# Reordering VectorE's and ScalarE's work at stage borders of a twelve-stage transformer kernel, and halved output transfers

**Profiler page.** One profiled execution on the slowest core, in us unless ns is written; L12 is line 12 of the kernel. 1 busy time (PEld: TensorE's weight loads), 2 busy tenths in 40 slices (PEclk: granted clock), 3 DMA queues, 4 the chain that ended last, 5 costly groups with the idle time before them and its releaser, 6 DMA issues.

```text
span 2162.9 us, 27852 instructions
## 1 busy us (share of the span) xinstructions
PE 2143.1 (99%) x10882; PEld 1805.5 (83%) x10882; DVE 1314.5 (61%) x1826; ACT 1071.0 (50%) x1540; POOL 67.8 (3%) x107
## 2 busy tenths in 40 slices
PE   8999999999999999999999999999999999999998
PEld 7888999888888899988888888878888888878887
DVE  6556766555655677665565556685556556677554
ACT  6444554444444455444454446664445445655443
POOL 0000010000000001000000000010000000001000
PEclk9999999999999999999999999999999999999999
DMA  7766754766666574566666656337666665544663
GB/s 244 237 191 180 210 176 137 223 185 188 201 186 189 165 230 149 183 208 186 190 186 197 191 168 200 100 118 224 187 189 199 188 189 165 172 134 144 190 186 98
DMA packets 313654, 393.65 MB, mean 182 GB/s; under 512 B 17796, under 2 KB 272020, under 8 KB 313524
## 3 DMA queue, kind: packets, MB, share of 16 engines
q1 hardware_dynamic: 308832, 375.52, 57.6%
q0 software_dynamic: 4528, 16.29, 2.4%
q10 hardware_dynamic: 164, 0.06, 0.0%
HBM read 390.75 MB, written 1.05 MB: 181 GB/s over the span
## 4 chain that ended last, share of the span: by engine, by line
PE 94%; DVE 3%; ACT 1%; issue 1%; DMA 0%; POOL 0%; SPq 0%; POOLq 0%; DVEq 0%; ACTq 0%
PE bank L307 26%; PE bank L309 25%; PE bank L308 25%; PE bank L301 4%; PE bank L303 4%; PE bank L302 4%; PE bank L433 2%; DVE w_lo L291 1%; PE bank L446 1%; PE bank L1375 1%; ACT w_hi L284 1%; PE bank L909 1%; PE bank L1396 1%; DVE hidden L1796 0%; DVE xh L738 0%
## 5 line engine op out<-in xcount | busy, mean ns | idle before, releaser
L291 DVE TENSOR_TENSOR w_lo<-stage,w_hi 128x1024 fp32r<-128x1024 f32 x711 | 865.5, 1225 | 648.4 <-ACT w_hi L284 647.1
L284 ACT ACTIVATE w_hi<-stage 128x1024 fp32r<-128x1024 f32 x711 | 747.4, 1059 | 713.9 <-PE bank L309 567.8
L307 PE MATMUL bank<-w_hi,xt_hi 128*128 128x512 f32 x1760 | 700.2, 398 | 3.4 <-DVE scratch L1722 2.9
L309 PE MATMUL bank<-w_hi,xt_lo 128*128 128x512 f32 x1760 | 687.5, 391 | 0.0
L308 PE MATMUL bank<-w_lo,xt_hi 128*128 128x512 f32 x1760 | 686.4, 390 | 0.0
L307 PEld LDWEIGHTS bank<-w_hi,xt_hi 128*128 128x128 f32 x1760 | 331.0, 188 | 72.5 <-DVE scratch L1722 3.7
L309 PEld LDWEIGHTS bank<-w_hi,xt_lo 128*128 128x128 f32 x1760 | 330.6, 188 | 70.6
L308 PEld LDWEIGHTS bank<-w_lo,xt_hi 128*128 128x128 f32 x1760 | 331.5, 188 | 64.3
L307 PE MATMUL bank<-w_hi,mt_hi 128*128 128x512 f32 x768 | 304.1, 396 | 1.8 <-DVE mt_lo L506 1.8
L309 PE MATMUL bank<-w_hi,mt_lo 128*128 128x512 f32 x768 | 300.1, 391 | 0.0
L308 PE MATMUL bank<-w_lo,mt_hi 128*128 128x512 f32 x768 | 299.3, 390 | 0.0
(11 more groups left out here) (263 smaller groups left out, 1413.9 us busy)
## 6 DMA issues: line engine op xcount, KB each, us to landing
stage<-in_ffn_w SPq DMA_DIRECT2D x352, 256.0 KB, 3.3
stage<-in_ffn_w_in SPq DMA_DIRECT2D x352, 256.0 KB, 3.3
stage<-in_ffn_w SPq DMA_DIRECT2D x88, 512.0 KB, 3.7
stage<-in_ffn_w_out SPq DMA_DIRECT2D x88, 512.0 KB, 3.7
stage<-in_w_in SPq DMA_DIRECT2D x80, 512.0 KB, 4.2
stage<-in_mix_w_in SPq DMA_DIRECT2D x56, 512.0 KB, 4.2
stage<-in_w_out SPq DMA_DIRECT2D x16, 512.0 KB, 4.4
stage<-in_mix_w_out SPq DMA_DIRECT2D x16, 512.0 KB, 3.4
```

Of the source, the lines that this page charges most:

```text
L284: act.activation(w_hi[:, u % RING, :], stage[:, u % STAGED, :], ACT.Copy).then_inc(S["hi_ready"], 1)
L291: dve.tensor_tensor(w_lo[:, u % RING, :], stage[:, u % STAGED, :], f32(w_hi[:, u % RING, :]), ALU.subtract).then_inc(S["lo_ready"], 1)
L307: pe.matmul(o, m_hi, hi, start=first, stop=False)
L309: return pe.matmul(o, m_lo, hi, start=False, stop=last)
```

**Starting point.**

| | before |
|---|---|
| time, median of 3 | 2165.68 us (2165.36 to 2165.88) |
| profiled execution, its own time | 2165.18 us |
| its span in the profile | 2162.9 us |
| TensorE matmul busy | 2143.1 us (99%) |
| VectorE busy | 1314.5 us (61%) |
| ScalarE busy | 1071.0 us (50%) |
| GpSimd busy | 67.8 us (3%) |
| HBM | 181 GB/s over the span |
| granted TensorE clock | 1.0, full in all slices |

**Task.**

```python
def first_block(x, ...):                       # stages 0 to 5
    for l in range(2):
        x = layer_norm(ALPHA * x + 0.5 * swiglu(x, ffn1_w13[l], ffn1_w2[l]), ...)
        x = layer_norm(ALPHA * x + mixer(x, ...), ...)
        x = layer_norm(ALPHA * x + 0.5 * swiglu(x, ffn2_w13[l], ffn2_w2[l]), ...)

def second_block(x, ...):                      # stages 6 to 11
    for layer in range(2):
        h = swiglu_2(rms_norm(x, g[0]), ffn_w_in[layer, 0], ffn_w_out[layer, 0])
        x = x + 0.5 * rms_norm(h, g[1])
        h = token_mixer(rms_norm(x, g[2]), ...)
        x = x + rms_norm(h, g[3])
        h = swiglu_2(rms_norm(x, g[4]), ffn_w_in[layer, 1], ffn_w_out[layer, 1])
        x = x + 0.5 * rms_norm(h, g[5])

def swiglu_2(h, w_in, w_out):                  # hidden width 2816
    g, u = jnp.split(h @ w_in, 2, axis=-1)
    return (jax.nn.silu(g) * u) @ w_out

def token_mixer(h, ...):
    proj = h @ w_in                            # 8 attention heads of 64; 4 mLSTM heads of 128
    # attention on aq, ak, av; five-tap depthwise convolution and silu on (mq, mk);
    # mLSTM forward and backward on mq, mk, mv and the gates
    return jnp.concatenate([attn_out, mlstm_out], axis=-1) @ w_out
```

**Modification.** It has five parts. In a feed-forward stage ScalarE copies tile 1's last turned hidden values before it converts two weight units, and not after. At the start of a feed-forward stage that follows `mix2`, VectorE computes the variance before the rests up to unit 6. In `mix2`, at head 4, the third convolution input is made before two weight rests, and the fourth before the taps (3, 4) of the second pair. The last stage's final update of x is done in two halves. The output is written in four transfers of 128 x 512 instead of two of 128 x 1024.

```diff
@@ act_ffn
             act_silu(act, s, 1, STEPS - 1)
+            act_h(act, s, 1, STEPS - 1)
             hi_upto(act, b + n + 5)
-            act_h(act, s, 1, STEPS - 1)
             if s + 1 < len(STAGES):
                 hi_upto(act, b + n + 6)
                 act_xt(act, s + 1, 0)
@@ dve_ffn
                 dve_norm_start(dve, s - 1, 1)
+                if STAGES[s - 1] == "mix2":
+                    dve_norm_var(dve, s - 1, 1)
                 lo_upto(dve, b + 6)
-                dve_norm_var(dve, s - 1, 1)
+                if STAGES[s - 1] != "mix2":
+                    dve_norm_var(dve, s - 1, 1)
                 dve_norm_x(dve, s - 1, 1)
@@ x_at
-            return 4 * s + 2 * t + h + 1 if s < BLOCK2 else 4 * BLOCK2 + 2 * (s - BLOCK2) + t + 1
+            if s < BLOCK2:
+                return 4 * s + 2 * t + h + 1
+            return 4 * BLOCK2 + 2 * (s - BLOCK2) + (t if s + 1 < len(STAGES) else 2 * t + h) + 1
@@ dve_norm_x
-                dve.scalar_tensor_tensor(x[:, t, :], r[:, t, :], rstd[:, t:t + 1], x[:, t, :], ALU.mult, ALU.add)\
-                   .then_inc(S["x_ready"], 1)
+                w = D if s + 1 < len(STAGES) else D // 2
+                for c in range(0, D, w):
+                    dve.scalar_tensor_tensor(x[:, t, c:c + w], r[:, t, c:c + w], rstd[:, t:t + 1], x[:, t, c:c + w],
+                                             ALU.mult, ALU.add).then_inc(S["x_ready"], 1)
@@ dve_mix2
+                if h == 4:
+                    conv_in(2)
                 lo_upto(dve, base + units_by_head(h) + RING)
...
                 if h == 4:
-                    conv_in(2)
+                    conv_in(3)
                     conv_taps(1, (3, 4))
-                    conv_in(3)
@@ block.sync
             for t in range(NT):
-                sp.wait_ge(S["x_ready"], x_done(len(STAGES) - 1, t))
-                sp.dma_start(out[0, t * P:(t + 1) * P, :], x[:, t, :]).then_inc(S["x_out"], 16)
-            sp.wait_ge(S["x_out"], 32)
+                for h in range(2):
+                    c = slice(h * 512, (h + 1) * 512)
+                    sp.wait_ge(S["x_ready"], x_at(len(STAGES) - 1, t, h))
+                    sp.dma_start(out[0, t * P:(t + 1) * P, c], x[:, t, c]).then_inc(S["x_out"], 16)
+            sp.wait_ge(S["x_out"], 64)
```

**Effect.** Run time stayed within half a per cent, down by 0.41%.

The changed kernel takes 2157.22 us (median of 6 runs, 2156.80 to 2157.53) against 2165.78 us of the kernel before (median of 6, 2165.36 to 2166.32). The ratio is 0.9959, with a 95% interval of 0.9949 to 0.9969: 8.6 us faster, a gain that the interval separates from nothing, where 5.0 us had been forecast.

The account below looks back on a forecast made before the run. TensorE was taken to bound the kernel; gains of 2.9, 1.5, 0.7 and 0.2 us sum to 5.3, less 0.3 gives 5.0 us, to 2160.7 us, range 2159.0 to 2162.8.

Parts of the forecast that it names:

- two convolution inputs: In mix2, third input falls into VectorE's 1.77 us gap, fourth is ready before TensorE idles: all 2.9 us gained.
- the turned values: Seven feed-forward stage ends: ScalarE's copy goes before two weight conversions, removing low-part waits listed at 1.8 us: 1.5 us.
- the variance: Feed-forward start after mix2: reciprocal root hides under VectorE's 1.23 us weight rest; two such places: 0.7 us.
- the tail: After the last matmul: halved final update and half-size writes; first write some 0.6 us sooner, last 0.1 later: 0.2 us.
- TensorE bounds the kernel: Whole kernel: TensorE busy 2143.1 of 2162.9 us, named waits about 13 us; no matmul removed, so only waits and tail gain.
- the list of waits: TensorE's profiled waits, taken as stop sizes: 2.9 us for the fourth convolution input, 1.8 us for the turned low part.
- the room behind the transposes: Feed-forward stage ends: the turned copy, put first, should fit under 1.36 us of six matmuls at 0.227 us pitch.
- 0.3 us given back by later waits: Whole kernel: 0.3 us subtracted from the summed gains because the next wait takes it back.
- The way to a slower kernel: Seven stage ends: delayed weight conversions make ScalarE's next turned input late, 7 us, about 2167.5 us; slower by over 0.2%: 0.03.

Follow-up runs that it names:

- the four kernels: The kernel before with one edit each: turned copy first, 2162.42 us; convolution inputs moved, 2163.08; variance moved, 2164.48; turned copy behind a third conversion, 2172.28.

**Why the prediction was right in its mechanism and too small in its size.**

The kernel after is 8.6 us faster (2157.22 against 2165.78 us, ratio 0.9959, interval 0.9949 to 0.9969). The forecast was 5.0 us, 2160.7 us with a range of 2159.0 to 2162.8, so the time fell below the range. It was added up as 2.9 us for two convolution inputs, 1.5 for the turned values, 0.7 for the variance and 0.2 for the tail, less 0.3.

The main cause of the gain is that TensorE, which bounds the kernel, no longer stops at eleven places where it had stood for VectorE. From the 31st matmul to the last (the first thirty hang on the loading of x), the starts come 8.48 us sooner, all of it in steps at those places; the tail behind the last matmul gives 0.46 us more.

- **TensorE bounds the kernel, and the change can only win from its waits and the tail: right.** The changed kernel has the same 10882 matmuls, and VectorE and ScalarE are as busy as before (1314.2 and 1070.8 us).
- **The size of a stop was read from the list of waits: this step failed.** The forecast took 2.9, 1.8 and 0.7 us from that list and the timeline's idle times. The list counts a stop from the drawn end of the matmul, 0.39 us after its start, though the next one starts 0.23 us after it when nothing waits; that hides 0.16 us. The second matmul after a stop starts 0.31 to 0.34 us after the first and not 0.23 us, another 0.08 to 0.11 us. So a stop behind a 128x512 matmul costs some 0.26 us more than is listed. With ScalarE's copy of the turned values put behind one more weight conversion, the stops at the seven stage ends became longer: their listed waits grew from 1.8 to 8.4 us, and the starts came 6.59 us later, so the missing part did not grow with the stop. The prediction had the 0.227 us from start to start in hand and used it only for the room behind the transposes. The Trainium skill, "Perfetto Trace Analysis", section "Identifying the Most-Contended Engine", says that matmul busy time is no good measure of the distance to the roofline, because pipelined instructions look smaller in the trace. The trace agrees that busy time misleads, as it fell by 3.0 us with no matmul less; but here a matmul is drawn longer (0.39 us) than its spacing (0.23 us).
- **The turned values, 1.5 us of a listed 1.8: the largest miss.** With nothing changed but ScalarE's copy, put ahead of the two conversions, the kernel took 2162.42 us against 2166.02 us, 3.6 us less, and the starts gained 3.63 us. That it would fit under six matmuls was right: VectorE's rest of it is done 0.25 us before the seventh asks for it (1812.84 and 1813.09 us at the last of the seven places).
- **The convolution inputs, 2.9 us: right in every movement, short in size.** The third input went into VectorE's idle time and the fourth was ready before TensorE asked. Moved alone, they brought 3.61 us by the starts, 1.7 us at each place where 1.43 us of idle time was listed; the times (2163.08 against 2166.02 us) would also fit 2.9 us.
- **The variance, 0.7 us: half of what it is.** Alone it gained 1.49 us by the starts (2164.48 against 2166.02 us, an interval that reaches no change). In the kernel before, TensorE stopped both before the eight transposes and between their two halves. The first stop delayed their start by 0.50 us, of which 0.34 us are listed. The second is not listed at all: the fifth transpose starts 0.22 us after the fourth, where 0.11 us is usual, but the drawn end of the fourth (0.27 us) covers that. After each stop the next transpose comes another 0.06 us late. The forecast hid the reciprocal root under VectorE's weight rest; in the run it falls into VectorE's 0.6 us wait for ScalarE ahead of that rest.
- **The tail, 0.2 us: 0.46 us.** In the four kernels without the halved update and transfers the tail was 7.27 to 7.29 us, as before the change (7.28 us), and 6.82 us with them. The last write lands 2.0 us after its issue with 256 KB, and took 2.6 us with 512 KB, while its issue comes 0.1 us later. The Trainium skill, "DMA: Bandwidth & Descriptors", section "Anatomy of one DMA — SWDGE (gpsimd) path", fits a DMA that GpSimd issues as about 2.0 us and bytes over 436 GB/s, an estimated 3.2 us for 512 KB and 2.6 us for 256 KB. These writes, issued by SyncE, took 2.6 and 2.0 us: the trace agrees in the difference of 0.6 us and not in the sums.
- **0.3 us given back by later waits: there was none.** The three parts alone gain 8.73 us by the starts (3.63, 3.61 and 1.49), and together 8.48 us. The 0.25 us between lies outside the eleven steps, which come to 8.5 us alone as well as together. No new wait stands in TensorE's list after.
- **The way to a slower kernel, weight conversions that delay the next turned input: it did not happen, with next to no room left over.** The first turned half is copied 0.64 us after its transposes begin, both before and after (1819.71 to 1820.35 us, and 1814.48 to 1815.12 us). But in the kernel before ScalarE had stood idle for 1.76 us ahead of that copy, and in the kernel after its three conversions end just as the copy starts:

```profile
1820.35 0.60 ACT L742 ACTIVATE xt_hi<-bank 128x512 fp32r<-128x512 f32 x1 [1.76 <-PE bank L446]
```

```profile
1811.90 0.39 ACT L501 ACTIVATE mt_hi<-bank 128x256 fp32r<-128x256 f32 x1 [1.10 <-PE bank L433]
...
1812.18 2.94 ACT L284 ACTIVATE w_hi<-stage 128x1024 fp32r<-128x1024 f32 x3
...
1815.12 1.09 ACT L749 ACTIVATE xt_hi<-bank 128x512 fp32r<-128x512 f32 x2
```

It is the same at all seven stage ends: 1.75 to 1.76 us of idle time before, none after. At the place shown ScalarE waits 1.10 us ahead of the copy of the hidden values instead, and TensorE's gain takes most of the rest. The prediction had given this way little chance without working out the room, and that it just sufficed was luck.

The matmuls and the tail add up to 8.9 us, while the spans of the two profiled executions differ by 8.1 us. The remainder lies in the start: the second of TensorE's two waits for the loading of x let the transposes start 7.36 to 8.29 us after the start of the span in the six executions that were profiled, with nothing changed there. In the one of the kernel after it was the latest, 0.83 us later than in the one of the kernel before. The median times, 8.6 us apart, lie between the two.

**What to carry to other kernels.**

When an engine with pipelined instructions bounds a kernel, measure a stop from start to start and compare it with the spacing of undisturbed instructions. Many short waits are worth far more than their listed sum (1.8 us listed, 3.6 us real, at seven stops), long ones relatively little more (8.4 us listed, 10.2 us real, at the same seven), because what the list leaves out was the same amount for each stop. A stop shorter than what the drawn end covers is in no list. What feeds such an engine within a stage border should go first on the engines that also prepare distant work, and a short operation whose input is ready belongs into the gap before a waiting one. Work out first how much idle time that engine has ahead of its next urgent piece: here it was 1.76 us, and next to nothing of it was left.

**What was not expected of the hardware.**

After a stop the second 128x512 matmul starts 0.31 to 0.34 us after the first, and the ones behind it every 0.23 us, at the full granted clock: a stop costs 0.08 to 0.11 us beyond its own length. The weight loads show where it goes. In the kernel before, at a stage end:

```profile
1818.24 0.47 PE L307 MATMUL bank<-w_hi,mt_hi 128*128 128x512 f32 x1 [0.31 <-DVE mt_lo L506]
1818.32 0.19 PEld L308 LDWEIGHTS bank<-w_lo,mt_hi 128*128 128x128 f32 x1
1818.55 0.40 PE L308 MATMUL bank<-w_lo,mt_hi 128*128 128x512 f32 x1
1818.55 0.19 PEld L309 LDWEIGHTS bank<-w_hi,mt_lo 128*128 128x128 f32 x1
```

In an undisturbed row the load for the next matmul begins with the matmul ahead of it (1818.55 and 1818.55). Right after the stop it begins 0.08 us behind it, and the matmul follows its load by 0.23 us in both cases. This is not peculiar to stops: in both kernels the same late load, and starts 0.31 to 0.34 us apart, stand at 184 places where a first 128x512 matmul follows smaller ones without any wait. Why the load comes late there is open.

With the starts laid side by side, single steps of 0.15 us can be told in one profile each, whereas the medians of 10 and 25 timed runs left an interval of about 2 us on either side.
